# Half of the gate products moved into the attention stage, with q, k and the differences of v read as split pairs from DRAM

## The chip, the cores and the metric

The kernel runs on one core of a Trainium2 chip. The metric is the device time of one execution in microseconds (us); lower is better.

## The reference, cut to what matters

One decoder layer on x [2048, 1024], float32. Everything below works on one projection of the normalised input; the change touches its last 24 tiles of 128 columns (the gates) and the stick-breaking attention.

```python
h = layer_norm(x)
proj = h @ w_in                       # 40 tiles of 128 columns: 16 for the mixers, 24 gates
h_a, bg_a, cg_a, q, k, v, u_c, v_c, gate_logits = split(proj)
y_a = short_conv_mixer(h_a, bg_a, cg_a)                    # 3 taps along the sequence
# attention, 4 heads x 64, per block of queries, strictly causal:
z = q_blk @ k.T * 64 ** -0.5
log_not = where(strict, -softplus(z), 0.0)
a = where(strict, exp(log_sigmoid(z) + sum of log_not over the later keys), 0.0)
y_b = a @ v
y_c = spatial_gating(gelu(u_c), gelu(v_c))                 # chunks of 128, LN over v_c
gates = sigmoid(gate_logits + b_gate)
merged = sum over i of gates[:, :, i] * (branches[i] @ w_br[i])
h = layer_norm(ALPHA * h + merged @ w_o)
h = layer_norm(ALPHA * h + moe_ffn(h))                     # 16 experts, top 2
```

## The kernel before, in words

The program is a row of stages, each a block in which the five engines run their own in-order instruction lists and meet only through semaphores. A stage begins on every engine when all engines, SyncE (SP) included, have ended the one before. Each float32 product is made of three passes: an operand is split in a high part, which ScalarE (ACT) copies out, and a low part, the difference, which VectorE (DVE) or GpSimd (POOL) makes, and TensorE (PE) multiplies high by high, high by low and low by high.

- **norm_and_project** (tiles named np_): LayerNorm, transposes of h into hT_hi and hT_lo, and the first 16 column tiles of the projection. A tile of 128 columns is four **units** of 512 tokens; a unit is `product_unit`, 8 x 3 matmuls 512 wide, which ACT then evacuates and SP stores to DRAM (projT_scratch). SP loads the next weight tile (w_raw), ACT and DVE split it.
- **gates_and_local_mixers** (gm_): the other 24 tiles, 96 units, each evacuated with a sigmoid (gm_out). Four accumulators, so PE can be three units ahead of ACT. Between the units lie the convolution (DVE), and for each of 16 chunks the gating mixer: transposes of gelu(v_c) and v (gm_vc_ps, gm_v_ps), statistics (DVE), the power -0.5, a scale and a shift (POOL: gm_mv, gm_vn), a small product (gm_fT). The chunk is handed on over `turned`, `normed`, `vn_done`, `mixed`. v goes to DRAM in natural layout (v_scratch).
- **Presplit** runs beside it: the experts' gate and up weights are loaded in 32 chunks [128, 1024] (ps_raw), ACT copies the high part (`high_chunk`, L126), POOL makes the low part (L132), issues the store of the pair (L134) and the load of the next chunk (L119) (`low_chunk`). There is one ps_raw and one ps_pair. `SPLITS` gives 1, 1, 1, 1, 2, 2 chunks to the six weight tiles of a pass.
- **attention** (at_): 40 **groups** (head, 512 queries, 512 keys), the keys of a block of queries from the last part to the first, the first group of a block being the diagonal one. 16 blocks, 16 diagonal groups. For each 128 queries of a group: `scores` (two matmuls into at_z_ps), `survive` (ACT: sigmoid of -z into at_s), on diagonal groups `mask` (POOL), `scan` (DVE: running product from the last key to the first, which starts from the result of the group before). Then `turn` (16 transposes of the group, 10 on a diagonal one, into at_t_ps), `high` (ACT, at_b_hi), `low` (DVE, at_b_lo), `values` (two matmuls per 128 keys into at_y_ps, with the differences of neighbouring rows of v as the weights, at_dv). At the end of a block ACT copies the lower half of at_y_ps, DVE adds the halves, POOL adds the last row of v and SP stores it. q, k and v of a head come raw from DRAM, each twice (q and k in both halves of the partitions, v also one row later); ACT splits q and k (L885, L886), POOL makes their low parts (L805, L809) and the differences (L817, L821).
- **merge_branches** (mb_): the three branch products, gated. Its weights w_br are loaded by SP during the attention stage.
- Then mix_out, the dispatch, and the experts.

The order around the change is written out by hand in the loops of each engine: step s of the attention loop gives PE the scores of group s, the turns of group s - 2 and the values of group s - 3.

## Time and profile before

| | us |
|---|---|
| median of 3 runs | 2211.96 |
| lowest and highest | 2211.47, 2213.04 |
| the profiled execution | 2211.9 |
| its span in the profile | 2210.4 |
| first gate product to the last | 428.1 to 979.2 |
| first score product to the last values product | 1004.3 to 1332.8 |
| first product of merge_branches | 1345.7 |

A row of the timeline begins with the start in us from the span's start, then the busy time, the engine and the line; in square brackets stands the idle time of the engine before the instruction and what ended it. PEld is the weight load of TensorE, which overlaps its products. A row of the windows view gives for each engine the busy time, with the instructions in parentheses. The end of a product is modelled (a product 512 wide is shown as 0.39 us long though the next begins 0.23 us after it), so distances between starts are used here, not durations.

### The profile page before, as it was taken

To read this page: it belongs to the slowest core of one execution; us is meant where nothing else is said; L and a number is where in the kernel's file an instruction comes from. 1 tells how busy PE (TensorE), PEld (TensorE's weight loads), DVE (VectorE), ACT (ScalarE), POOL (GpSimd) and SP (SyncE) were. 2 spreads that over 40 slices of the span, in tenths; PEclk is the share of its full clock that TensorE was granted. 3 is DMA by queue.
4 is the path that set the end of the run, shared out by engine and by line. 5 is a ranking of instruction groups with operands and counts; after the bars stand their busy time and mean duration, and the time that the engine had idled before them with its cause. 6 is when DMAs were issued, how large, how long until landed. Compare 5 with 4: busy or idle time off the path is not lost. (4 is left out here: it accounts for less than half of the span.)

```text
span 2210.4 us, 25926 instructions
## 1 busy us (share of the span) xinstructions
PE 1883.4 (85%) x8520; PEld 1501.4 (68%) x8521; DVE 804.0 (36%) x1167; ACT 502.0 (23%) x734; POOL 616.1 (28%) x520
## 2 busy tenths in 40 slices
PE   3799999999999999970777776884999909999996
PEld 3688888787878788750666665663888806677663
DVE  6700000021110211100899996666333222333232
ACT  1211111122322323211566552002111101111010
POOL 5500000022222222222554520000444441444343
PEclk9899999999999999995889998997999859999998
DMA  6622212354645546444222006897333264515410
GB/s 218 209 69 74 76 66 76 103 188 157 243 163 198 212 155 246 159 173 114 63 65 58 14 10 195 259 269 221 105 114 115 94 256 167 205 42 201 161 55 29
DMA packets 143094, 309.51 MB, mean 140 GB/s; under 512 B 36924, under 2 KB 55996, under 8 KB 134204
## 3 DMA queue, kind: packets, MB, share of 16 engines
q1 hardware_dynamic: 127548, 238.98, 33.1%
q0 software_dynamic: 15488, 69.81, 9.0%
q8 instruction: 31, 0.51, 0.1%
q14 instruction: 27, 0.22, 0.0%
HBM read 190.11 MB, written 120.21 MB: 140 GB/s over the span
## 5 line engine op out<-in xcount | busy, mean ns | idle before, releaser
L57 DVE TENSOR_TENSOR w_lo<-w_raw,w_hi 128x1024 fp32r<-128x1024 f32 x41 | 54.7, 1334 | 690.8 <-ACT w_hi L51 690.5
L65 PE MATMUL gm_acc<-hT_hi,w_hi 128*128 128x512 f32 x768 | 301.5, 393 | 4.5 <-ACTq L542 4.5
L66 PE MATMUL gm_acc<-hT_lo,w_hi 128*128 128x512 f32 x768 | 299.5, 390 | 0.0
L67 PE MATMUL gm_acc<-hT_hi,w_lo 128*128 128x512 f32 x768 | 299.5, 390 | 0.0
L1022 DVE TENSOR_TENSOR_SCAN at_s<-at_s 128x512 f32<-128x512 f32 (+3 forms) x160 | 184.4, 1208 | 87.2 <-POOL at_s L828 86.9
L65 PE MATMUL np_acc<-hT_hi,w_hi 128*128 128x512 f32 (+1 forms) x512 | 203.3, 397 | 3.5 <-DVE hT_lo L318 2.5
L67 PE MATMUL np_acc<-hT_hi,w_lo 128*128 128x512 f32 (+1 forms) x512 | 201.7, 394 | 0.0
L66 PE MATMUL np_acc<-hT_lo,w_hi 128*128 128x512 f32 (+1 forms) x512 | 201.7, 394 | 0.0
L65 PEld LDWEIGHTS gm_acc<-hT_hi,w_hi 128*128 128x128 f32 x768 | 144.5, 188 | 35.2 <-ACTq L542 4.9
L67 PEld LDWEIGHTS gm_acc<-hT_hi,w_lo 128*128 128x128 f32 x768 | 144.4, 188 | 30.2
L66 PEld LDWEIGHTS gm_acc<-hT_lo,w_hi 128*128 128x128 f32 x768 | 144.7, 188 | 29.5
L554 ACT ACTIVATE gm_out<-gm_acc,gm_b_gate 128x512 f32<-128x512 f32 x96 | 66.1, 689 | 371.6 <-PE gm_acc L67 371.5
L132 POOL TENSOR_TENSOR ps_pair<-ps_raw,ps_pair 128x1024 fp32r<-128x1024 f32 x32 | 76.7, 2397 | 219.7 <-ACT ps_pair L126 219.7
L1889 PE MATMUL ex_y<-dn_raw,ex_hT_sb 128*128 x304 | 133.7, 593 | 1.2 <-DVE ex_o L1912 1.2
L1854 PE MATMUL ex_gu<-gu_w,ex_xT_hi 128*128 x304 | 128.2, 422 | 5.1 <-DVE ex_xT_lo L1902 5.1
L953 PE MATMUL at_z_ps<-at_k,at_q_hi 128*128 128x512 f32 (+3 forms) x160 | 69.3, 436 | 72.0 <-POOL at_k L809 65.7
L1422 PE MATMUL mo_out<-mo_w_hi,mo_m_hi 128*128 128x512 f32 x256 | 103.5, 404 | 24.4 <-DVE mo_m_lo L1382 24.4
L1856 PE MATMUL ex_gu<-gu_w,ex_xT_hi 128*128 x304 | 120.1, 395 | 0.0
L1855 PE MATMUL ex_gu<-gu_w,ex_xT_lo 128*128 x304 | 119.9, 394 | 0.0
L65 PEld LDWEIGHTS np_acc<-hT_hi,w_hi 128*128 128x128 f32 x512 | 97.6, 191 | 25.0 <-issue 3.5
L1202 PE MATMUL mb_acc<-mb_y_hi,mb_w_hi 128*128 128x512 f32 x192 | 79.6, 415 | 39.6 <-DVE mb_part L1177 26.9
L67 PEld LDWEIGHTS np_acc<-hT_hi,w_lo 128*128 128x128 f32 x512 | 97.6, 191 | 20.9
(195 smaller groups left out, 3259.9 us busy)
## 6 DMA issues: line engine op xcount, KB each, us to landing
ex_split_scratch<-ps_pair POOLq DMA_DIRECT2D x32, 1024.0 KB, 5.1
gu_w<-ex_split_scratch SPq DMA_DIRECT2D x32, 1024.0 KB, 9.3
mb_gate<-projT_scratch SPq DMA_DIRECT2D x36, 768.0 KB, 8.8
projT_scratch<-gm_out SPq DMA_DIRECT2D x96, 256.0 KB, 2.5
w_raw<-w_in_in SPq DMA_DIRECT2D x42, 512.0 KB, 3.8
ps_raw<-gu_w_in POOLq DMA_DIRECT2D x33, 512.0 KB, 6.4
projT_scratch<-np_out SPq DMA_DIRECT2D x64, 256.0 KB, 2.4
np_x<-x_in SPq DMA_DIRECT2D x18, 512.0 KB, 3.4
```

The source lines that it names most:

```text
L65: nc.tensor.matmul(out, w_hi[:, b, w], hT_hi[:, k, x], start=k == 0, stop=False)
L66: nc.tensor.matmul(out, w_hi[:, b, w], hT_lo[:, k, x], start=False, stop=False)
L67: last = nc.tensor.matmul(out, w_lo[:, b, w], hT_hi[:, k, x], start=False, stop=k == KT - 1)
L132: ps.nc.gpsimd.tensor_tensor(ps.pair[:, 1], ps.raw[:], f32(ps.pair[:, 0]), ALU.subtract).then_inc(ps.low, 1)
L953: nc.tensor.matmul(out, q_hi[:, slot, rows], k_st[:, slot, keys], start=True, stop=False)
L1022: nc.vector.tensor_tensor_scan(x, x, x, start, ALU.mult, ALU.min).then_inc(scanned, 1)
L1202: nc.tensor.matmul(out, w_hi[:, ik, c], y_hi[:, b, ik], start=k == 0, stop=False)
L1422: nc.tensor.matmul(o, m_hi[:, b, k], w_hi[:, k, x], start=k == 0, stop=False)
L1854: nc.tensor.matmul(gu_ps[:, c], xT_hi[:, i], w(0, cols), start=i == 0, stop=False)
L1855: nc.tensor.matmul(gu_ps[:, c], xT_lo[:, i], w(0, cols), start=False, stop=False)
L1856: last = nc.tensor.matmul(gu_ps[:, c], xT_hi[:, i], w(1, cols), start=False, stop=i == GUC - 1)
L1889: last = nc.tensor.matmul(y[:, c], hT_sb[:, e], w.rearrange("p o n -> p (o n)"), start=e == 0, stop=e == EG - 1)
```

## The change

What it does, stage by stage:

- norm_and_project: 28 of the 32 chunks of the presplit are made here, four for each pair of column tiles, one behind every second unit (ACT behind the evacuation of units 1 and 3 of a tile, POOL in a loop of its own).
- gates_and_local_mixers: 12 of the 24 gate tiles, 48 units. The four passes are written out, 12 units in each, with the transposes of a chunk ahead of unit 2, 4, 6, 8 of a pass (`turn_at`) and its small product ahead of unit 5, 7, 9, 11 (`mix_at`). POOL makes the differences of v's columns before the transposes, and what is stored is the pair of high and low part of each difference (dv_scratch). One split is made for each of the 12 tiles: a chunk of the experts, then q and k in 8 chunks (to qk_split_scratch), then the last three of the experts. The loads of a pass are issued in the pass before; for the first pass they stand ahead of the loads of the small constants.
- attention_and_gates: PE runs the other 12 gate tiles, 48 units in quarters of 6 products, between the attention's own work: 8 quarters before the first step, then 4 or 5 in each of 41 steps (`due`), one in each of four slots and the fifth at the end. The turns and values of a group come one step after its scores. q, k and the differences are loaded as pairs of high and low part. There are 2 score buffers for 3, 6 buffers at_s for 12, 3 turn buffers of 512 columns for 2 of 1024, 2 pairs at_b for 4 of twice the width, one at_y for two, and 2 gate accumulators. POOL issues the stores of y.
- merge_branches: SP loads w_br here, ahead of its first loads of y and of the gates.

```diff
+                with pool.Fori(EARLY // 2, GATES // 2) as j:
+                    for i in range(4):
+                        n = 4 * (j - EARLY // 2) + i
+                        low_chunk(pool, ps, n, n + 1)
...
+                            if t % 2 == 1:
+                                high_chunk(act, ps, 4 * (j - EARLY // 2) + 2 * b + t // 2)
...
-    SPLITS = (1, 1, 1, 1, 2, 2)
-    split_of = lambda q, i, x: sum(SPLITS) * q + sum(SPLITS[:i]) + x
+    UNITS = PER * TT
+    turn_at = {2 + 2 * k: k for k in range(CH)}
+    mix_at = {5 + 2 * k: k for k in range(CH)}
...
+        def split_source(n):
+
+            x = n - FIRST_QK
+            return qk_rows[x // 2, x % 2] if 0 <= x < QK_CHUNKS else ps.src[n if x < 0 else n - QK_CHUNKS]
+
+        def split_target(n):
+
+            x = n - FIRST_QK
+            return qk_split[x] if 0 <= x < QK_CHUNKS else ps.dst[n if x < 0 else n - QK_CHUNKS]
...
+                load_v(0)
+                load_conv(0)
                 sp.dma_start(bg[:], b_gate).then_inc(small_loaded, 16)
                 sp.dma_start(wsT[:], sg_w).then_inc(small_loaded, 16)
...
+                        if v == UNITS - 2 and q + 1 < TT:
+                            load_v(q + 1)
+                            load_conv(q + 1)
...
-                pool.wait_ge(ps.loaded, 16 * (N_CHUNKS + 1))
+                for q in range(TT):
+                    difference(q)
+                    for k in range(CH):
+                        normalise(CH * q + k)
+                        if k < PER:
+                            split(PER * q + k)
+                pool.wait_ge(ps.stored, 16 * (N_CHUNKS + QK_CHUNKS + 1))
...
+                        if t == 1:
+                            high_chunk(act, ps, FIRST_QK - 1 + g)
+                        if v == 0:
+                            act.wait_ge(v_loaded, 32 * q + 32)
+                            nc.scalar.activation(vcT[:], vcT[:], ACT.Gelu_apprx_tanh).then_inc(gelu_v, 1)
+                        if v == 2:
+                            act.wait_ge(u_loaded, 16 * q + 16)
+                            nc.scalar.activation(uT[:], uT[:], ACT.Gelu_apprx_tanh).then_inc(gelu_u, 1)
...
-    Z = 3
-    R = 12
-    RT = 4
-    RC = 2
+    Z = 2
+    R = 6
+    TB = 3
+    RB = 2
+    KS = 5
+    QS = 2
+    GB = 2
+    QUARTERS = 4
+    AHEAD = 8
...
+    FIRST = GATES + LOCAL_GATES
+    UNITS = TT * (COLS - FIRST)
+    TOTAL = QUARTERS * UNITS
+    STEPS = G + 2
+    due = lambda s: AHEAD + (TOTAL - AHEAD) * s // (G + 1) if s <= G + 1 else TOTAL
+    finished = lambda s: range(due(s) // QUARTERS, due(s + 1) // QUARTERS)
...
+                def load_k(x):
+                    h, kb = divmod(x, PARTS)
+                    if x >= KS:
+                        sp.wait_ge(z_done, QT * (last_use[x - KS] + 1))
+                    for part in range(2):
+                        sp.dma_start(f32(k_sb[part * DH:(part + 1) * DH, x % KS]), qk_part(K, h, kb, part)
+                                     ).then_inc(k_loaded[x % KS], 16)
...
+                def take_y(x):
+                    h = x // PARTS
+                    r, other = head_rows(h), head_rows(h + 1)
+                    act.wait_ge(av_done, QT * (last_of[x] + 1))
+                    act.wait_ge(consts, 1)
+                    if x > 0:
+                        act.wait_ge(y_stored, 16 * x)
+                    nc.scalar.copy(y_sb[r], y_ps[other]).then_inc(y_copied, 1)
...
+                for s in range(STEPS):
+                    if s >= 2 and s - 2 in last_of:
+                        take_y(last_of.index(s - 2))
+                    turn_group = s - 1 if 1 <= s <= G else None
+                    if turn_group is not None:
+                        for k in range(3):
+                            high(QT * turn_group + k)
+                    if s < G:
...
+                        high(QT * turn_group + 3)
+                    for u in finished(s):
+                        gate_unit(u)
+                    if s + 1 < G:
+                        for j in range(2):
+                            survive(QT * (s + 1) + j)
...
+                    while quarter[0] < upto:
+                        u, part = divmod(quarter[0], QUARTERS)
+                        m, t = FIRST + u // TT, u % TT
+                        if part == 0:
+                            if t == 0:
+                                pe.wait_ge(w_split, m + 1)
+                            if u >= GB:
+                                pe.wait_ge(evacuated, u - GB + 1)
+                        ks = range(KT // QUARTERS * part, KT // QUARTERS * (part + 1))
+                        op = product_unit(nc, acc[:, u % GB], w_hi, w_lo, hT_hi, hT_lo, m % 2, part_cols(t), ks)
+                        if part == QUARTERS - 1:
+                            op.then_inc(product_done, 1)
+                        quarter[0] += 1
...
+                for s in range(STEPS):
+                    here = due(s + 1) - due(s)
+                    slot = lambda i: gates(due(s) + min(i, here))
+                    turning = 1 <= s <= G
+                    if turning:
+                        for k in range(3):
+                            turn(QT * (s - 1) + k)
+                    if s < G:
+                        scores(QT * s + 2)
+                    slot(1)
+                    if turning:
+                        values(QT * (s - 1))
+                        turn(QT * (s - 1) + 3)
+                    if s < G:
+                        scores(QT * s + 3)
+                    slot(2)
+                    if turning:
+                        values(QT * (s - 1) + 1)
+                    slot(3)
+                    if turning:
+                        values(QT * (s - 1) + 2)
+                    slot(4)
+                    if s + 1 < G:
+                        scores(QT * (s + 1))
+                    if turning:
+                        values(QT * (s - 1) + 3)
+                    if s + 1 < G:
+                        scores(QT * (s + 1) + 1)
+                    gates(due(s + 1))
...
+                    if s < G:
+                        scan(QT * s)
+                    if turning:
+                        low(QT * (s - 1))
+                        low(QT * (s - 1) + 1)
+                    if s < G:
+                        scan(QT * s + 1)
+                    if turning:
+                        low(QT * (s - 1) + 2)
+                    if s < G:
+                        scan(QT * s + 2)
+                    if turning:
+                        low(QT * (s - 1) + 3)
+                    if s < G:
+                        scan(QT * s + 3)
...
+                sp.dma_start(w_raw[:], w_br).then_inc(w_loaded, 16)
```

POOL in the second pass of gates_and_local_mixers. Before, in the third and fourth tile of a pass (gm_mv is the power, gm_vn scale and shift, ps_pair the split):

```order
L529 TENSOR_TENSOR gm_mv<-gm_mv,gm_half 128x1
L530 REGISTER_ALU
L531 TENSOR_TENSOR gm_vn<-gm_vn,gm_g 128x256
L533 TENSOR_TENSOR gm_vn<-gm_vn,gm_b 128x256
L131 REGISTER_ALU
L132 TENSOR_TENSOR ps_pair<-ps_raw,ps_pair 128x1024
L134 ISA
L134 DMA ex_split_scratch<-ps_pair 128x2048
L119 ISA
L119 DMA ps_raw<-gu_w_in 128x1024
```

And in the change, the third chunk of the pass, the third split, the fourth chunk and the first work of the next pass:

```order
L573 TENSOR_TENSOR gm_mv<-gm_mv,gm_half 128x1
L575 TENSOR_TENSOR gm_vn<-gm_vn,gm_g 128x256
L577 TENSOR_TENSOR gm_vn<-gm_vn,gm_b 128x256
L583 TENSOR_TENSOR ps_pair<-ps_raw,ps_pair 128x1024
L586 DMA qk_split_scratch<-ps_pair 128x2048
L588 DMA ps_raw<-projT_scratch 128x1024
L573 TENSOR_TENSOR gm_mv<-gm_mv,gm_half 128x1
L575 TENSOR_TENSOR gm_vn<-gm_vn,gm_g 128x256
L577 TENSOR_TENSOR gm_vn<-gm_vn,gm_b 128x256
L561 COPY gm_vT<-v_last 128x2
L563 COPY v_last<-gm_vT 128x2x4
L568 TENSOR_TENSOR gm_vT<-gm_vT 128x2x512
```

Chunks and splits alternate as before, but there are four chunks to three splits, and the fourth chunk's work stands behind the third split, whose high part ACT makes after unit 9 of 12.

SP at the start of the same stage. Before:

```order
L466 DMA gm_b_gate<-b_gate_in 128x24
L467 DMA gm_wsT<-sg_w_in 128x512
L469 DMA gm_bias<-sg_b_in 64x128 x4
L471 DMA gm_g<-sg_ln_g_in 128x256
L472 DMA gm_b<-sg_ln_b_in 128x256
L473 DMA gm_cw<-conv_w_in 128x6
```

In the change:

```order
L496 DMA gm_vcT<-projT_scratch 128x2x512
L497 DMA gm_vT<-projT_scratch 128x2x512
L505 DMA gm_conv_u<-projT_scratch 128x2x512
L505 DMA gm_conv_c<-projT_scratch 128x2x512
L505 DMA gm_conv_b<-projT_scratch 128x2x512
L514 DMA gm_b_gate<-b_gate_in 128x24
L515 DMA gm_wsT<-sg_w_in 128x512
L517 DMA gm_bias<-sg_b_in 64x128 x4
L519 DMA gm_g<-sg_ln_g_in 128x256
L520 DMA gm_b<-sg_ln_b_in 128x256
L521 DMA gm_cw<-conv_w_in 128x6
```

The five large loads now stand ahead of the nine small ones, on the last of which ACT, DVE and POOL wait.

PE within the attention loop, away from its ends. Before (at_z_ps scores, at_t_ps turns, at_y_ps values):

```order
L970 MATMUL at_t_ps<-ident,at_s 128x128 x8
L992 MATMUL at_y_ps<-at_b_hi,at_dv 128x512
L992 MATMUL at_y_ps<-at_b_lo,at_dv 128x512
L992 MATMUL at_y_ps<-at_b_hi,at_dv 128x512
L992 MATMUL at_y_ps<-at_b_lo,at_dv 128x512
L953 MATMUL at_z_ps<-at_k,at_q_hi 128x512
L954 MATMUL at_z_ps<-at_k,at_q_lo 128x512
```

In the change, from the start of a step (at_acc is a gate unit's accumulator):

```order
L1023 MATMUL at_t_ps<-ident,at_s 128x128 x12
L1013 MATMUL at_z_ps<-at_k,at_q 128x512
L1014 MATMUL at_z_ps<-at_k,at_q 128x512
L68 MATMUL at_acc<-hT_hi,w_hi 128x512
L69 MATMUL at_acc<-hT_lo,w_hi 128x512
L70 MATMUL at_acc<-hT_hi,w_lo 128x512
L68 MATMUL at_acc<-hT_hi,w_hi 128x512
L69 MATMUL at_acc<-hT_lo,w_hi 128x512
L70 MATMUL at_acc<-hT_hi,w_lo 128x512
L1036 MATMUL at_y_ps<-at_b_hi,at_dv 128x512
L1036 MATMUL at_y_ps<-at_b_lo,at_dv 128x512
L1023 MATMUL at_t_ps<-ident,at_s 128x128 x4
```

Six gate products stand between the turns of a group and the first of its values, and again between each of the next ones.

## Rows read from the trace of the kernel before

**Rows 1.** Windows: gates, attention, merge. Window, length, PE, PEld, DVE, ACT, POOL, PEclk, DMA share, GB/s.

```profile
428.00:979.30 551.30, 544.57 (x2496) 445.09 (x2496) 94.29 (x156) 151.37 (x190) 143.09 (x142) 1.00 0.55 191
1004.20:1332.80 328.60, 222.97 (x1184) 185.83 (x1184) 270.79 (x287) 170.15 (x321) 138.64 (x118) 0.84 0.22 50
1345.70:1521.00 175.30, 142.25 (x576) 112.34 (x576) 121.07 (x177) 18.71 (x17) 0.00 (x0) 0.94 0.89 256
```

**Rows 2.** Waits of PE from 980 to 1350: total, times, longest.

```profile
PE at_z_ps L953 <- POOL at_k L809: 65.7, 2, 40.7
...
PE mb_acc L1202 <- DVE mb_y_lo L1154: 12.7, 1, 12.7
```

**Rows 3.** Timeline of ACT: two neighbouring evacuations of gate units.

```profile
653.00 0.69 ACT L554 ACTIVATE gm_out<-gm_acc,gm_b_gate 128x512 f32<-128x512 f32 x1 [3.82 <-PE gm_acc L67]
658.44 0.69 ACT L554 ACTIVATE gm_out<-gm_acc,gm_b_gate 128x512 f32<-128x512 f32 x1 [4.75 <-PE gm_acc L67]
```

**Rows 4.** Groups by line and shape, 980 to 1345: busy us, mean ns, idle before.

```profile
L1022 DVE TENSOR_TENSOR_SCAN at_s<-at_s 128x512 f32<-128x512 f32 x112 | 147.6, 1367 | 0.1
L970 PE MATMUL at_t_ps<-ident,at_s 128*128 128x128 f32 x544 | 77.8, 286 | 19.2 <-issue 19.1
...
L900 ACT ACTIVATE at_s<-at_z_ps 128x512 f32<-128x512 f32 x112 | 65.1, 624 | 17.2 <-PE at_z_ps L954 17.0
...
...
L992 PE MATMUL at_y_ps<-at_b_hi,at_dv 128*128 128x512 f32 x112 | 50.3, 449 | 39.4 <-issue 39.4
...
L1027 DVE TENSOR_TENSOR at_b_lo<-at_t_ps,at_b_hi 128x512 fp32r<-128x512 f32 x16 | 10.6, 661 | 0.0
L1041 DVE TENSOR_TENSOR at_y<-at_y_ps,at_y_low 64x512 f32<-64x512 f32 x16 | 10.5, 659 | 4.4 <-DMA yT_scratch<-at_y 2.3 <-ACT at_y_low L925 2.0
...
L908 ACT CAST at_b_hi<-at_t_ps 128x512 fp32r<-128x512 f32 x16 | 9.4, 585 | 19.3 <-PE at_t_ps L970 19.3
L925 ACT COPY at_y_low<-at_y_ps 64x512 f32<-64x512 f32 x16 | 9.3, 583 | 13.0 <-PE at_y_ps L992 12.7
```

**Rows 5.** Timeline of PE: after a wait of 1.74 us, and after 3.89 us.

```profile
1247.20 1.06 PE L970 MATMUL at_t_ps<-ident,at_s 128*128 128x128 f32 x8 [1.74 <-issue]
1248.02 0.48 PE L953 MATMUL at_z_ps<-at_k,at_q_hi 128*128 128x512 f32 x1
...
1182.37 0.76 PE L992 MATMUL at_y_ps<-at_b_hi,at_dv 128*128 128x512 f32 x1 [3.89 <-issue]
1189.69 0.47 PE L992 MATMUL at_y_ps<-at_b_hi,at_dv 128*128 128x512 f32 x1
```

**Rows 6.** Timeline of DVE: four scans 512 wide in one row.

```profile
1313.49 4.80 DVE L1022 TENSOR_TENSOR_SCAN at_s<-at_s 128x512 f32<-128x512 f32 x4
```

**Rows 7.** Timeline of POOL: a chunk's power and shift, a load's issue, two splits.

```profile
663.33 0.56 POOL L529 TENSOR_TENSOR gm_mv<-gm_mv,gm_half 128x1 f32<-128x1 f32 x1 [9.84 <-DVE gm_mv L647]
...
665.37 0.74 POOL L533 TENSOR_TENSOR gm_vn<-gm_vn,gm_b 128x256 f32<-128x256 f32 x1
...
695.46 2.40 POOL L132 TENSOR_TENSOR ps_pair<-ps_raw,ps_pair 128x1024 fp32r<-128x1024 f32 x1 [7.24 <-ACT ps_pair L126]
...
699.13 0.56 POOL L119 DMA_DIRECT2D ps_raw<-gu_w_in  x1
706.51 2.39 POOL L132 TENSOR_TENSOR ps_pair<-ps_raw,ps_pair 128x1024 fp32r<-128x1024 f32 x1 [6.82 <-ACT ps_pair L126]
```

**Rows 8.** Timeline: starts of three stages on ACT and PE.

```profile
435.15 1.28 ACT L51 ACT_TABLE_LOAD   x1 [10.94 <-DMA gm_cw<-conv_w_in]
...
1004.25 0.47 PE L953 MATMUL at_z_ps<-at_k,at_q_hi 128*128 128x128 f32 x1 [25.02 <-POOL at_k L809]
```

**Rows 9.** DMA issues by tile: KB each, median us from issue to landing.

```profile
projT_scratch<-gm_out SPq DMA_DIRECT2D x96, 256.0 KB, 2.5
...
w_br_raw<-w_br_in SPq DMA_DIRECT2D x1, 3072.0 KB, 10.6
...
gm_conv_b<-projT_scratch SPq DMA_DIRECT2D x4, 512.0 KB, 11.3
```

700 lines of the change are left out of this document (321 added, 379 removed).

## The prediction

> **What bounds the kernel now.** I read the windows first. While the 24 gate tiles are made PE is busy in 544.6 of 551.3 us at the full clock, 2.4 GHz; in the attention stage it is busy in 223 of 328.6 us with DVE busy in 271, and the clock granted is 0.84 on average, which means that part of it ran at 1.2 GHz [rows 1]. So one stage is bound by PE and the next by DVE, and the change puts work of the first beside the second. The waits of PE show two places more: 65.7 us for the low part of k, in two waits, and 12.7 us at the start of merge_branches [rows 2]. These stages follow each other without overlap, so every us saved between the first gate product (428.1) and the first of merge_branches (1345.7) is a us of the run. That stretch is 551.2 + 25.1 + 328.5 + 12.9 = 917.7 us.
>
> **Prices of PE.** Two evacuations stand 5.44 us apart [rows 3]: that is a unit of 24 products, 0.227 us each. Eight turns take 1248.02 - 1247.20 = 0.82 us, 0.103 each [rows 5].
>
> **norm_and_project.** It gets 28 splits, each a copy on ACT, 2.4 us on POOL and two DMA issues. PE gets nothing; the cover is the slack of the four accumulators. The chain load, copy, low part, store and next load has one buffer. Where two splits followed directly it took 706.51 - 695.46 = 11.05 us, against 10.88 for two units [rows 3, 7]. A lag of 0.17 x 28 = 5 us builds up, less than three units, so PE hardly stops for it, but the last split ends the stage: POOL needs 699.13 + 0.56 - 695.46 = 4.2 us behind ACT [rows 7]. I take +4, between 0 (the loads land sooner beside fewer transfers) and +12 (the whole lag and tail).
>
> **gates_and_local_mixers.** 96 units are 522 of the 551 us; 29 are the mixers' products and waits, and stay. 48 units: 261 + 29 = 290. Two waits are new:
> - The first pass. The constants used to be there at 435.15, 7 us after the first product, and ACT began with a table load of 1.28 us [rows 8]. Now five loads of 512 KB stand ahead of them; a load behind such a batch landed after 11.3 us [rows 9]. I take the constants at 14 us. ACT then loads a table, splits a weight tile, evacuates unit 0, loads another table and makes the gelu, some 5.5 us, and PE, which wants the gelu after two units (10.9 us), waits till 19.5: 8 us. Bounds: 1 (constants at 7) and 13 (7 + 11.3).
> - The fourth chunk of each pass. On POOL it stands behind the third split, which needs ACT's copy after unit 9. POOL is free 6.3 us after that unit's end (evacuation, copy, 4.2 us); the power, DVE's step, scale and shift take 665.37 + 0.74 - 663.33 = 2.8 [rows 7]. That is 9.1 us after unit 9, and PE asks after one unit, 5.4. It waits 3.7 us, four times: 15. Bounds 0 and 20.
>
> After a wait of 3.89 us a product stood at 1182.37, and PE came back to full pace by 1189.69; after 1.74 us there was no loss [rows 5]. The first costs up to half of 7.3 us. I add 10 for the five waits (0 to 17). Phase: 290 + 8 + 15 + 10 = 323 (290 to 335).
>
> **The gap to the attention.** Before, 25.0 us [rows 8]: the last split and the reload behind it, then q and k loaded and split by ACT and POOL. Now the last split stands two units before the end, and q and k come split. Left: an evacuation and its store, 0.7 + 2.5 us [rows 3, 9], the last store of y_c behind it, some 3, then six loads, issued at about 0.6 each, the last landing some 3 us later by the nearest small transfer, the 2.5 of rows 9: 12 us (8 to 16).
>
> **The attention stage.** Gates 48 x 5.44 = 261.1. Scores: 112 queries' tiles 512 wide [rows 4] and, for 16 diagonal groups, widths of 128, 256 and 384, 69,632 columns, twice: 272 products of 512, 61.7 us. Values the same, 61.7. Turns 544 x 0.103 = 55.8 [rows 4]. PE: 440 us. DVE has scans (1.2 us at 512 when POOL is quiet [rows 6], 1.37 on average [rows 4]), lows of 0.66 for each 128 keys where one did 256, y and 12 weight tiles: some 300. So PE becomes the bound if nothing chains it to the others. A full step: turns 1.6, scores 1.8, values 1.8, 4.5 quarters 6.1: 11.3 us. The longest chain across engines in a step: PE reaches the second values after 6.1 us (turns, two scores, two quarters, a first values), ACT's copy 0.6, DVE's low 0.66 and last scan 1.2 [rows 4, 6] with 0.1 to 0.2 for each hand-over end at 9.0. So 2.3 us are spare. The spare is missing where a block of queries ends: ACT copies half of y (0.58) behind its last sigmoid (0.6), DVE adds (0.66), scans (1.2), makes the low part (0.66) [rows 4]: 4.1 us from the step's start, and PE asks for that low part after 2.7 (9 turns, scores, a quarter). It waits 1.4 us, 15 times: 21. These waits lie nearer to 1.74 than to 3.89, so no loss of clock is counted. Stage: 461 (440 to 500). The cover of ACT and DVE is the gate work; without it the chain of 9 us would be the step.
>
> In the queues: SP's loads of k and q for a block stand behind waits for a gate unit's evacuation, at most a step late, and are wanted one step later, so I count nothing; POOL's masks stand behind the last add of y and its DMA issue, 2 us, once per block, inside the 15 waits.
>
> **The start of merge_branches.** Now w_br (3072 KB, 10.6 us alone [rows 9]) is loaded here ahead of y. The 12.9 us before the first product [rows 2] become 12.9 + 12 + 2 for y's store by POOL's queue: 27 (18 to 32). PE's later work there is unchanged.
>
> **Sum.** 323 + 12 + 461 + 27 = 823 for 917.7: -95; with +4 of the first stage, -91. The profiled execution took 2211.9, its span 2210.4, and the median is 2211.96, so the difference carries over: 2121 us. The terms' bounds give 756 to 883 with 0 to +12, 2050 to 2189; they will not all fall on one side.
>
> **Rivals.**
> - None of the new waits matters (other loads land early, POOL is ahead): 290 + 12 + 440 + 27 = 769, -149 + 4: 2067. For it: PE kept its pace with mixers between units before [rows 1]. Against: the fourth chunk's order is fixed. 0.13 for 2055 to 2090.
> - The short buffers tie the engines together (two score tiles, two at_b pairs): hand-overs make each step 1 us longer, 2160. For it: ACT's in-order list holds a gate evacuation ahead of two sigmoids. Against: 2.3 us spare. 0.16 for 2150 to 2207.
> - Slower: the same mechanism with more than 91 / 40 = 2.3 us per step beyond what is counted; at 4 us it is 2121 + 160 = 2281. It decides when the chain passes 13.6 us, with 9.0 worked out. 0.04.
> - The clock: short waits at the block ends and hand-overs bring 1.2 GHz. In the gates stage, with four accumulators in turn, the clock was 1.00; in the attention 0.84 [rows 1], where waits of 3.9 us came before slow products [rows 5]. If half of the 461 us of work ran at 1.2 GHz it would cost 230 us: 2351. It turns slower from 91 us of work at half pace. 0.03.
> The Trainium skill, TensorE: Matmul & The Clock Gate, section "A second HAM failure mode: psum-queue depth-cycling", says that a kernel of 512-wide products which went round its accumulators idled between groups often enough for the clock to swing between its levels. By that rule this rival would be the likeliest, since the change goes round two gate, two score and three turn accumulators; the trace disagrees for the gates stage (1.00).
> - The gates are not really beside the attention: the order of PE shows them interleaved, so 0.01.
>
> **Chances.** The forecast (2090 to 2150) 0.63, the rivals as above. A measurement can tell 0.2%, about 4.4 us. Faster 0.91, same 0.02, slower 0.07. Range 2065 to 2175, which leaves out some 0.05 below and 0.14 above.
>
> **What would show it.** First gate product to last about 323 us, with a wait of 8 us ahead of the third unit, and four of 3.7 before a small product, released by POOL's shift. Attention: PE busy over 90%, clock near 1.00, DVE about two thirds, waits of PE on at_b_lo at block ends only, first score to last value 461. Merge: first product some 20 us after its stage begins. The prediction is wrong if PE waits in every step, if the clock there is below 0.95, or if POOL's split delays norm_and_project by more than 12 us.

## The result and the profile after

| | before | after | predicted |
|---|---|---|---|
| median of 4 runs each, us | 2212.29 (2211.47 to 2213.04) | 2118.82 (2118.4 to 2119.38) | 2121 (2065 to 2175) |
| ratio | | 0.9576 [0.9564, 0.9588] | |
| span of the profiled execution | 2210.4 | 2117.9 | |
| first gate product | 428.1 | 438.6 | + 4 |
| gates phase (first gate product to the last) | 551.2 | 310.6 | 323 |
| gap to the first score product | 25.1 | 12.5 | 12 |
| first score product to the last product of the stage (values before, a gate product after) | 328.5 | 471.6 | 461 |
| from there to the first product of merge_branches | 12.9 | 23.0 | 27 |
| from there to the end | 864.7 | 861.6 | the same |

The middle four rows give 817.7 us for 917.7 (823 predicted). With +10.5 ahead of them and -3.1 behind, the span is 92.5 us shorter.

Windows of the kernel after; the columns are those of [rows 1]. The last one is norm_and_project with the splits beside it:

```profile
438.60:749.20 310.60, 293.81 (x1344) 236.01 (x1344) 84.54 (x160) 90.48 (x112) 84.33 (x95) 0.96 0.55 188
761.70:1236.80 475.10, 459.84 (x2336) 383.25 (x2336) 280.46 (x347) 204.87 (x395) 64.48 (x95) 1.00 0.25 76
1256.30:1431.60 175.30, 143.11 (x576) 114.26 (x576) 121.87 (x177) 17.72 (x16) 0.00 (x0) 0.90 0.88 262
118.00:422.00 304.00, 304.00 (x1341) 251.89 (x1342) 34.73 (x14) 73.64 (x96) 94.30 (x81) 1.00 0.62 210
```

In the attention stage PE is now busy in 97% of the window at a granted clock of 1.00, where it was busy in 68% at 0.84 [rows 1]. DVE has 280 us of work in 475. The stage changed its bound from DVE to PE, which the runs with more work on DVE below confirm. In norm_and_project PE is busy in every us of the window, so 28 splits beside it cost it nothing there.

Waits of PE in the kernel after: total, times, longest.

```profile
PE mb_acc L1283 <- DVE mb_y_lo L1235: 22.9, 1, 22.9
PE mb_acc L1283 <- DVE mb_part L1258: 22.2, 8, 6.2
PE gm_acc L68 <- ACTq L609: 15.7, 1, 15.7
PE at_z_ps L1013 <- DMA at_k<-qk_split_scratch: 12.3, 1, 12.3
PE gm_fT L650 <- POOL gm_vn L577: 12.2, 4, 3.2
PE at_y_ps L1036 <- DVE at_b_lo L1091: 11.3, 9, 1.8
PE gm_vc_ps L663 <- ACT gm_vcT L626: 4.6, 1, 4.6
```

Four waits of the prediction are there by name: the fourth chunk's shift (four times), the gelu of the first pass, the low part at block ends, the first load of k. The 65.7 us for POOL's low part of k [rows 2], 25.0 of them in the gap and 40.7 inside the attention, are gone.

**The fourth chunk of a pass**, timeline of DVE, ACT, POOL and PE after. The statistics of the chunk are ready at 502.96 (L719). POOL's next instruction is the third split, which waits for ACT's copy (L129), behind the evacuation at 507.58:

```profile
502.81 0.15 DVE L719 TENSOR_SCALAR gm_mv<-gm_mv 128x1 f32<-128x1 f32 x1
...
507.58 0.69 ACT L620 ACTIVATE gm_out<-gm_acc,gm_b_gate 128x512 f32<-128x512 f32 x1 [5.61 <-PE gm_acc L70]
508.16 1.04 ACT L129 CAST ps_pair<-ps_raw 128x1024 fp32r<-128x1024 f32 x1
...
509.28 2.40 POOL L583 TENSOR_TENSOR ps_pair<-ps_raw,ps_pair 128x1024 fp32r<-128x1024 f32 x1 [17.38 <-ACT ps_pair L129]
...
513.12 0.58 POOL L573 TENSOR_TENSOR gm_mv<-gm_mv,gm_half 128x1 f32<-128x1 f32 x1
...
516.08 1.02 PE L650 MATMUL gm_fT<-gm_wsT,gm_vn 128*64 128x128 f32 x8 [3.18 <-POOL gm_vn L577]
```

The chunk was ready 10.2 us before POOL took it up, and PE lost 3.18 us. Then the clock: timeline of PE behind that wait.

```profile
518.91 0.63 PE L69 MATMUL gm_acc<-hT_lo,w_hi 128*128 128x512 f32 x1
519.33 0.54 PE L70 MATMUL gm_acc<-hT_hi,w_lo 128*128 128x512 f32 x1
519.71 0.39 PE L68 MATMUL gm_acc<-hT_hi,w_hi 128*128 128x512 f32 x1
519.94 0.39 PE L69 MATMUL gm_acc<-hT_lo,w_hi 128*128 128x512 f32 x1
```

Starts are 0.42 to 0.43 us apart up to 519.33 and 0.23 from 519.71: 1.2 GHz for 3.6 us behind a wait of 3.2 (the granted clock from 516.08 to 519.71 is 0.53), which costs half of it, 1.8 us. This fourth chunk costs PE some 5 us, of which its wait is 3.2.

**The end of norm_and_project**, timeline of POOL after:

```profile
426.51 2.33 POOL L135 TENSOR_TENSOR ps_pair<-ps_raw,ps_pair 128x1024 fp32r<-128x1024 f32 x1 [6.74 <-ACT ps_pair L129]
429.50 0.55 POOL L137 DMA_DIRECT2D ex_split_scratch<-ps_pair  x1 [0.66 <-POOL ps_pair L135]
430.13 0.56 POOL L122 DMA_DIRECT2D ps_raw<-gu_w_in  x1
438.42 0.10 POOL L590 MEMSET gm_half<- 128x1 f32 x1 [7.73 <-POOLq L199]
```

The last product of the stage begins at 422.54, the last split 4 us later, and then POOL stands for 7.73 us between its last DMA issue and the next stage. The prediction counted the split and its issues, not this. The reload issued at 430.13 lands 5.6 us after its issue. Line L122, 425 to 440:

```profile
DMA to landing us min/median/max: 5.6/5.6/5.6
```

That is 435.74, and the next stage begins 2.68 us later.

### The profile page after: what moved, and what is told of

It is laid out like the page before. It is cut to its first block and busy times, and to the rows that moved or that the text cites. A ratio compares the mean times of both kernels' runs of the same rounds, so it can differ in the third digit from the quotient of the medians.

```text
span 2117.9 us, 25191 instructions
## 1 busy us (share of the span) xinstructions
PE 1868.4 (88%) x8520; PEld 1490.7 (70%) x8521; DVE 825.2 (39%) x1230; ACT 502.5 (24%) x754; POOL 569.9 (27%) x529
## 5 line engine op out<-in xcount | busy, mean ns | idle before, releaser
L60 DVE TENSOR_TENSOR w_lo<-w_raw,w_hi 128x1024 fp32r<-128x1024 f32 x40 | 68.0, 1699 | 454.3 <-ACT w_hi L54 454.3
L68 PE MATMUL gm_acc<-hT_hi,w_hi 128*128 128x512 f32 x384 | 157.5, 410 | 15.7 <-ACTq L609 15.7
L69 PE MATMUL gm_acc<-hT_lo,w_hi 128*128 128x512 f32 x384 | 153.5, 400 | 0.0
L70 PE MATMUL gm_acc<-hT_hi,w_lo 128*128 128x512 f32 x384 | 152.6, 397 | 0.0
L68 PE MATMUL at_acc<-hT_hi,w_hi 128*128 128x512 f32 x384 | 152.0, 396 | 0.0
L70 PE MATMUL at_acc<-hT_hi,w_lo 128*128 128x512 f32 x384 | 151.5, 394 | 0.0
L69 PE MATMUL at_acc<-hT_lo,w_hi 128*128 128x512 f32 x384 | 151.4, 394 | 0.0
L135 POOL TENSOR_TENSOR ps_pair<-ps_raw,ps_pair 128x1024 fp32r<-128x1024 f32 x28 | 66.9, 2388 | 210.0 <-ACT ps_pair L129 210.0
L1091 DVE TENSOR_TENSOR at_b_lo<-at_t_ps,at_b_hi 128x512 fp32r<-128x512 f32 (+3 forms) x160 | 93.3, 603 | 72.7 <-ACT at_b_hi L941 72.5
L1283 PE MATMUL mb_acc<-mb_y_hi,mb_w_hi 128*128 128x512 f32 x192 | 80.2, 418 | 45.1 <-DVE mb_y_lo L1235 22.9
L941 ACT CAST at_b_hi<-at_t_ps 128x512 fp32r<-128x512 f32 (+3 forms) x160 | 79.7, 526 | 148.2 <-PE at_y_ps L1036 128.9
```

What stands on the lines that cost most here:

```text
L68: nc.tensor.matmul(out, w_hi[:, b, w], hT_hi[:, k, x], start=k == 0, stop=False)
L69: nc.tensor.matmul(out, w_hi[:, b, w], hT_lo[:, k, x], start=False, stop=False)
L70: last = nc.tensor.matmul(out, w_lo[:, b, w], hT_hi[:, k, x], start=False, stop=k == KT - 1)
L941: nc.scalar.copy(b_hi[:, u % RB, left(u):NT], t_ps[:, u % TB, left(u):NT]).then_inc(high_done, 1)
L1091: nc.vector.tensor_tensor(b_lo[:, u % RB, left(u):NT], t_ps[:, u % TB, left(u):NT], f32(b_hi[:, u % RB, left(u):NT]), ALU.subtract).then_i ...
L1283: nc.tensor.matmul(out, w_hi[:, ik, c], y_hi[:, b, ik], start=k == 0, stop=False)
```

## The experiments

All start from the changed kernel.

**Is the lag of the splits the price at the end of norm_and_project?** The high part one unit earlier:

```diff
-                            if t % 2 == 1:
+                            if t % 2 == 0:
                                 high_chunk(act, ps, 4 * (j - EARLY // 2) + 2 * b + t // 2)
```

> The last product of norm_and_project stood at 422.5 us in the changed kernel and the first gate product at 438.6, 15.9 us apart where the kernel before had 4.4. Here ACT's copy for each of the 28 splits stands behind units 0 and 2 of a tile instead of 1 and 3, so every split starts one unit (5.4 us) sooner. Theory: the tail of the last split (copy, low part, store, reload, 13 us from ACT's copy to the next stage) ends the stage; the gap shrinks by 5.4 us to 10 or 11, and the run takes 2113 to 2114. Rival: the splits lag behind PE because one buffer's chain is longer than two units; then the last split starts at the same time as before, the gap stays near 16 and the time at 2119.

2120.1 us (2117.6 to 2121.05), ratio 0.9591 [0.9575, 0.9607]; the first gate product stands at 438.1, for 438.6. On POOL the first split begins at 124.57, for 130.83 in the change, and the last at 426.04, for 426.51. So the start gained 6.3 us and the splits lost it again: 27 intervals of 11.17 us for 10.95, with ACT waiting for the load of ps_raw in both. The averages hide two parts. With the earlier copies ACT's wait for the load grows from 0.7 to 7.9 us over the first 13 intervals, which are 11.5 us on average: there the chain through the one buffer is the bound. After that they are 10.9 on average, the time of two units (10.88). In the change the first three are 12.2, 11.2 and 11.0 us and the others 10.89, with a wait of 1.6 to 1.8 us each time: it keeps PE's pace almost from the start. So the rival is right as to the end, which stays, but the chain is longer than two units only at first. Why it is 11.5 us there, and what holds it at PE's pace later, was not settled. Nothing was won by asking ACT sooner.

**What holds the stage's end?** The last reload of ps_raw is issued at the start of the next stage:

```diff
...
+                last = 2 * (GATES - 2)
+                for n in range(last - 4, last):
+                    low_chunk(pool, ps, n, n + 1 if n + 1 < last else None)
...
                 nc.gpsimd.memset(vT[:, :, 0:1], 0.0).then_inc(halo_done, 1)
+                load_chunk(pool, ps, FIRST_QK - 1)
```

> The last reload of the split buffer, which GpSimd issued at 430.1 us at the end of norm_and_project, is issued at the start of the next stage instead. In the changed kernel the next stage began only at 438.4, 7.7 us after that issue. Theory: a stage's end waits for what GpSimd's queue has under way; without the load only the store of 429.5 is left, so the gap of 15.9 us shrinks by 0.6 to 3 us. Rival: the end waits for GpSimd's instructions alone and the rest is a fixed cost of the loop's end; then it shrinks by the 0.6 us of the issue. If the store decides, nothing more than 0.6 is won either, and the landing of the store in the trace will stand at the stage's start.

One execution: 2118.87 us, span 2117.0. Timeline of POOL with the load moved:

```profile
429.11 0.55 POOL L137 DMA_DIRECT2D ex_split_scratch<-ps_pair  x1 [0.30 <-POOL ps_pair L135]
435.83 0.09 POOL L594 MEMSET gm_half<- 128x1 f32 x1 [6.17 <-POOLq L200]
...
436.39 0.56 POOL L122 DMA_DIRECT2D ps_raw<-gu_w_in  x1 [0.39 <-issue]
```

The store of 429.11 lands after 4.1 us. Line L137, 420 to 440:

```profile
DMA to landing us min/median/max: 4.1/4.1/4.1
```

The next stage begins 2.6 us earlier than in the change, and again 2.6 us behind the last landing of POOL's transfers (433.19), which is now the store's. In the run below where the store is issued last, the stage begins 2.67 us behind its landing (459.35 and 462.02). So the stage's end waits for the later of the two, whichever it is. The gates phase gave the gain back: 313.3 us for 310.6, with 6.0 us of waiting for the gelu in place of 4.6.

**The fourth chunk's work ahead of the third split**:

```diff
-                        if k < PER:
+                        if k < PER - 1:
                             split(PER * q + k)
+                    split(PER * q + PER - 1)
```

> GpSimd works on the fourth chunk of each pass ahead of the third split. Theory: the four waits of PE for gm_vn before the small product (12.2 us in all) are the price of that order and vanish; with the slow products behind them the phase from first to last gate product falls from 310.6 to 292 to 298 us, the run to 2101 to 2107. Rival: the waits only shift to the third split and to the differences of the next pass behind it, which stand later now; then PE waits at the transposes instead and the phase stays above 305.

2107.95 us (2107.22 to 2108.55), ratio 0.9535 [0.9519, 0.9551]: 10.9 us less than the change. Waits of PE in this kernel:

```profile
PE gm_vc_ps L664 <- DVE gm_vn L727: 5.5, 3, 2.5
PE gm_vc_ps L664 <- ACT gm_vcT L627: 5.5, 1, 5.5
```

and POOL in the same place as above:

```profile
502.62 0.15 DVE L720 TENSOR_SCALAR gm_mv<-gm_mv 128x1 f32<-128x1 f32 x1
...
502.85 0.55 POOL L573 TENSOR_TENSOR gm_mv<-gm_mv,gm_half 128x1 f32<-128x1 f32 x1 [11.15 <-DVE gm_mv L720]
```

The four waits on POOL's shift are gone, the power follows the statistics after 0.08 us. Three smaller ones take their place, one in each later pass, at the transposes of its third chunk: they need gm_vc_ps, which DVE frees with its step on the chunk before (L727). The phase is 298.5 us for 310.6: 12.1 us less, of which waits are 12.2 + 4.6 - 5.5 - 5.5 = 5.8, and the rest agrees with products that no longer run at 1.2 GHz (clock 0.98 for 0.96, 6 us of 310.6). Phase and time lie just above the 292 to 298 and the 2101 to 2107 expected, since part of the waits did shift as the rival said.

**The constants ahead of the five large loads**:

```diff
-                load_v(0)
-                load_conv(0)
                 sp.dma_start(bg[:], b_gate).then_inc(small_loaded, 16)
...
                 sp.dma_start(cw[:], conv_w).then_inc(small_loaded, 16)
+                load_v(0)
+                load_conv(0)
```

> In the first pass the nine small constants are issued ahead of the five large loads, as in the kernel before. Theory: ACT starts 6 us sooner (25.2 us idle before its first copy in the changed kernel), the wait of 4.6 us for the gelu at the first transposes vanishes, and the run gains 4 to 6 us: 2113 to 2115. Rival: the gelu and the differences then wait for the large loads, which land that much later, and the wait stays: 2117 to 2120.

2113.57 us (2111.65 to 2114.26), ratio 0.9558 [0.9542, 0.9574]: 5.3 us less. The wait for the gelu is gone from PE's list and the phase takes 305.6 us. In the change the constants were there at 451.67, 13 us after the first product:

```profile
451.67 1.05 ACT L54 CAST w_hi<-w_raw 128x1024 fp32r<-128x1024 f32 x1 [25.24 <-DMA gm_cw<-conv_w_in]
```

**Where does the gain of the whole change come from?** All 24 gate tiles in the gates phase again, still 12 splits, everything else as in the change:

```diff
-LOCAL_GATES = 12
+LOCAL_GATES = 24
...
-                        if t == 1:
-                            high_chunk(act, ps, FIRST_QK - 1 + g)
+                        if v in (1, 5, 9):
+                            high_chunk(act, ps, FIRST_QK - 1 + 3 * q + v // TT)
...
-    AHEAD = 8
+    AHEAD = 0
```

> All 24 gate tiles are computed in gates_and_local_mixers, none beside the attention; the rest of the change stays (pairs from DRAM, splits, short buffers, the same step order). Theory: the interleaving is what pays. The gates phase grows by 48 units, 262 us, to some 570; the attention stage without gates is bound by the chain across engines, 9 us a step by the prediction's working, 360 us (330 to 380), where it took 472 with them; the run takes 2118.8 + 262 - 112 = 2269 (2240 to 2290), slower than the kernel before. Rival: the split pairs and the shorter start are the gain and the interleaving adds little; then the attention runs in under 230 us and the time is under 2140.

2222.02 us, ratio to the kernel before 1.0034 [1.0019, 1.0049]; one of the ten executions took 8058.49 us, which nothing on record explains, and is not in the ratio. The profiled execution was the fastest, 2216.2. Windows of its gates phase and its attention, then the wait of PE that is largest in the latter:

```profile
438.50:1010.80 572.30, 553.72 (x2496) 451.04 (x2496) 98.08 (x171) 133.92 (x171) 84.87 (x96) 0.98 0.39 133
1023.30:1333.00 309.70, 236.89 (x1184) 173.59 (x1184) 262.22 (x335) 161.15 (x335) 75.63 (x94) 0.93 0.20 58
```

```profile
PE at_y_ps L1037 <- DVE at_b_lo L1092: 67.4, 88, 2.8
```

Without the interleaving the gain is gone: the theory is right in that, but its 2269 us and its attention of 360 were too long. Beside this kernel the change has a gates phase 261.7 us shorter and an attention 161.9 longer: 99.8 us of the gate products take up time in which PE waits or runs slow in this one. The rest of the change, taken as a whole (the split pairs, the splits in norm_and_project, the short buffers, the shorter step order, w_br behind the attention), is worth nothing. It isn't nothing in each part. Against before, the profiled execution has +10.4 ahead of the phase, +21.1 in it, -12.6 in the gap, -18.8 in the attention, +10.1 at the merge and -6 behind, +4.3 in sum. In the attention 40.7 us of waiting for POOL's low part of k fell away, and 67.4 us for at_b_lo came. Left open is what the pairs from DRAM would have gained alone, with the long buffers and the old order; by these terms it may be some of the 93 us, and no run has it.

A step of the attention without gates takes 309.7 / 40 = 7.75 us on average, waits included.

**How much room has DVE?** Two, and then six, dead statistics (128 x 512, 0.68 to 0.69 us each, and with the semaphore between them 0.70 to 0.72 from one start to the next) behind the last scan of every step; nobody waits for them but what follows them on DVE:

```diff
                     if s < G:
                         scan(QT * s + 3)
+                        for _ in range(2):
+                            dve.wait_ge(extra_done, done)
+                            nc.vector.bn_stats(extra[:], f32(hT_hi[:, 0, 0:NT])).then_inc(extra_done, 1)
+                            done += 1
```

> VectorE gets 2 more instructions at the end of each of the 40 steps (a statistic over 512 columns of hT_hi, 0.68 us each where the kernel makes them, 1.4 us a step, 56 us in all), which nothing uses. Theory: the attention stage is bound by TensorE and VectorE's chain has 2.3 us to spare in a step; the stage of 471.6 us grows by at most 12 us (where a block ends). Rival: the chain through the two at_b buffers is already the bound in most steps; then it grows by 40 to 56 us.

> VectorE gets 6 more of these instructions in each step, 4.1 us. Theory: 4.1 is 1.8 more than the spare 2.3, so the stage grows by 40 x 1.8 = 72 us (50 to 100), most of it in waits of TensorE for at_s or at_b_lo. Rival: the spare is larger than 4 us, since the scans and low parts overlap with waits of VectorE; then it grows by less than 25. If the chain was the bound all along it grows by over 150.

Two: 2119.48 us (2115.82 to 2123.26), ratio 0.9568 [0.9535, 0.96], attention 472.0 us for 471.6: 1.4 us more in each step cost nothing. Six, one execution: 2153.78 us, attention 504.4. Its window and its wait:

```profile
762.30:1266.70 504.40, 467.80 (x2336) 383.89 (x2336) 436.27 (x586) 203.81 (x393) 63.13 (x94) 0.99 0.23 71
```

```profile
PE at_y_ps L1038 <- DVE at_b_lo L1093: 36.0, 30, 3.4
```

Six take 4.2 us by their durations (0.694 x 6) and 4.3 by their distances. In 40 steps that is 167 to 173 us, and the stage grew by 32.8: (167 - 32.8) / 40 = 3.4 us of each step were spare on average, not the 2.3 of the theory, which expected 50 to 100 us more; nor is the spare above 4 us, as the rival had it. DVE is then busy in 86% of the stage.

**The waits at the block ends.** DVE makes the first low part ahead of the first scan there:

```diff
-                    if s >= 2 and s - 2 in last_of:
+                    ends = s >= 2 and s - 2 in last_of
+                    if ends:
                         sum_y(last_of.index(s - 2))
+                    if ends and turning:
+                        low(QT * (s - 1))
                     if s < G:
                         scan(QT * s)
                     if turning:
-                        low(QT * (s - 1))
+                        if not ends:
+                            low(QT * (s - 1))
                         low(QT * (s - 1) + 1)
```

> In the 15 steps behind the end of a block of queries VectorE makes the first low part right after adding y, ahead of the scan it did before it. The changed kernel has 9 waits of TensorE for at_b_lo, 11.3 us in all (expected were 15 of 1.4 us). Theory: the scan (1.2 us) stands in that chain; the waits fall to under 2 us and the attention stage from 471.6 to about 461 us, the run to 2108 to 2110. Rival: ACT's copy of y behind its last sigmoid is what ends last, then at most 3 us are won and the time is 2115 to 2119.

2109.19 us (2107.02 to 2110.2), ratio 0.9532 [0.9515, 0.955], 9.6 us less. Timeline of DVE at one block end, first in the change, then here:

```profile
905.28 0.69 DVE L1097 TENSOR_TENSOR at_y<-at_y,at_y_ps 64x512 f32<-64x512 f32 x1 [3.63 <-ACT at_y L950]
906.00 1.28 DVE L1087 TENSOR_TENSOR_SCAN at_s<-at_s 128x512 f32<-128x512 f32 x1
907.32 1.15 DVE L1091 TENSOR_TENSOR at_b_lo<-at_t_ps,at_b_hi 128x512 fp32r<-128x512 f32 x2
```

```profile
902.39 0.69 DVE L1097 TENSOR_TENSOR at_y<-at_y,at_y_ps 64x512 f32<-64x512 f32 x1 [3.63 <-ACT at_y L950]
903.11 0.69 DVE L1091 TENSOR_TENSOR at_b_lo<-at_t_ps,at_b_hi 128x512 fp32r<-128x512 f32 x1
903.72 1.56 DVE L1087 TENSOR_TENSOR_SCAN at_s<-at_s 128x512 f32<-128x512 f32 x1
```

In the change the values product behind 907.32 waited 1.33 us; here the wait is 0.5 us once in the whole stage, which takes 460.3 us. The scan lost its first place and nobody noticed: it has the spare time.

**The weights of merge_branches in four parts**, loaded between the first gates' tiles, each with a semaphore of its own:

```diff
-                sp.dma_start(w_raw[:], w_br).then_inc(w_loaded, 16)
...
+                load_w(0)
                 load_y(0)
-                for m in range(4):
-                    load_gates(0, m)
+                load_gates(0, 0)
+                load_w(1)
+                load_gates(0, 1)
...
-                act.wait_ge(w_loaded, 16)
                 for i in range(WP):
+                    act.wait_ge(w_parts[i], 16)
```

> w_br is loaded in four parts of 256 columns, the first ahead of y, the others between the loads of the gates, and ACT waits for each part on its own. Theory: the first product of merge_branches waits for 3 MB ahead of y; with a quarter of it ahead the 22.9 us before that product fall by 7 to 9 and the run to 2110 to 2113. Rival: the stage is bound by transfers for its whole length (DMA share 0.88), so the bytes put off delay the gates' loads and the time stays at 2117 to 2120.

2126.6 us (2123.36 to 2127.91), ratio 0.9603 [0.957, 0.9635]: 8 us slower than the change. Waits of PE in it:

```profile
PE mb_acc L1292 <- DVE mb_part L1267: 30.4, 8, 10.7
PE mb_acc L1292 <- DVE mb_y_lo L1244: 17.7, 1, 17.7
```

Theory and rival (2117 to 2120) were both too low. The first product comes 5.2 us sooner (17.7 for 22.9) and the later waits take 8.2 us more (30.4 for 22.2); from the first product to the end it is 11.5 us more (873.1 for 861.6). Two causes are possible, and no run parts them. The stage of the change moves 262 GB/s at a DMA share of 0.88 (last but one of its windows above), so what is moved to the front of the queue is missing behind it. And the parts are cut finer: from the last product of the attention on, in 200 us, there are 26,501 packets for 24,188, of which 4,556 for 1,480 are under 2 KB; a part of 768 KB landed after 12.6 us (median), where the whole 3072 KB took 10.1.

**The reload of a split issued ahead of its store**, with the copies of the first experiment:

```diff
+    load_chunk(pool, ps, ahead)
     pool.dma_start(ps.dst[bass.ds(n, 1)].rearrange("o p h n -> p (o h) n"), f32(ps.pair[:])).then_inc(ps.stored, 16)
-    load_chunk(pool, ps, ahead)
```

> As e1 (splits behind units 0 and 2), and in each split of norm_and_project GpSimd issues the reload ahead of the store. e1 changed nothing: its splits stood on average 11.17 us apart (from 124.57 to 426.04, 27 intervals), more than the 10.88 us of two units, so the start 6.3 us earlier was lost again by the end. Theory: the chain copy, low part, issues, landing is the bound; with the load issued 0.6 us sooner it needs 10.5, the splits keep pace with PE, the last one stands at 420 instead of 426, and the gap of 16 us before the first gate product shrinks to 10 or 11; the run 2112 to 2114. Rival: load and store in the queue at once slow each other, the period stays above 11 us and nothing is won (2118 to 2120).

2144.71 us (2143.54 to 2146.49), ratio 0.9692 [0.9674, 0.9711]: 26 us slower than the change, 25 slower than the first experiment. Timeline of POOL and ACT there:

```profile
380.53 0.56 POOL L122 DMA_DIRECT2D ps_raw<-gu_w_in  x1 [0.66 <-POOL ps_pair L135]
381.15 0.55 POOL L138 DMA_DIRECT2D ex_split_scratch<-ps_pair  x1
388.73 1.05 ACT L129 CAST ps_pair<-ps_raw 128x1024 fp32r<-128x1024 f32 x1 [9.42 <-DMA ex_split_scratch<-ps_pair]
```

ACT waits for the store now (the one ps_pair must be free), and the store came later: its median landing is 6.5 us, for 5.4 in the change, and the load's 5.2 for 6.0. The splits stand 12.0 us apart on average, the last at 449.34. With the store first ACT waits for the load, with the load first for the store: the order of the two decides which of them the chain runs through, and the store is the later here. The theory (2112 to 2114) and the rival (2118 to 2120) were both too low, and the first gate product stood at 462.2.

**The edits together.** First with the reload ahead:

> All at once: splits earlier and reload first, the fourth chunk ahead of the third split, constants first, the low part first at the ends of blocks. The single effects by the theory: 5, 11 (measured in e3), 5 (measured in e4), 10. If they add, the run takes 2118.8 - 31 = 2088 (2083 to 2094). If the stages ahead merely shift the waits, less: 2095 to 2105.

2113.89 us (2110.98 to 2119.62), ratio 0.9559 [0.9541, 0.9578]. That is outside both the 2083 to 2094 of the theory and the 2095 to 2105 of the rival. The gates phase is 288.1 us and the attention 461.3, so the three gains add; the first gate product at 464.8, late as in the run before (462.2), takes them back. Without that edit:

> The three edits that gained alone, together, and the splits of norm_and_project left as they were: the fourth chunk's statistics ahead of the third split, the constants ahead of the large loads, the first low part ahead of the scan where a block ends. They gained 10.9, 5.3 and 9.6 us alone in the medians, in different waits. Theory: they add, 2118.8 - 25.8 = 2093 us; the gates phase takes 288 to 292 us, first score to last values product 460 to 462, the first gate product stands at 438 to 439 again. Rival: part of the gain is given back, since a gates phase 20 us shorter brings the last split and the loads of the attention closer together: gap of 20 us or more in place of 12.5, and 2100 us or more.

2090.54 us (2086.88 to 2091.69), ratio to before 0.944 [0.9427, 0.9453], 28 us faster than the change. First gate product 439.5, phase 291.7, gap 12.5, attention 460.6, and 23.0 to the merge. Windows of these two stages:

```profile
439.50:731.20 291.70, 287.27 (x1344) 230.31 (x1344) 82.94 (x160) 90.65 (x112) 84.54 (x96) 0.99 0.58 200
743.70:1204.30 460.60, 459.45 (x2336) 383.18 (x2336) 280.81 (x346) 204.39 (x393) 51.63 (x94) 1.00 0.25 77
```

The rival of this run, a gap that grows to 20 us, did not come: it is the same 12.5.

## Why the prediction held, and where its steps missed

The sum of the stretch is 5 us off and the time 2, but that is less a proof of each term than of errors of both signs.

- **The mechanism was right.** PE's idle and slow time in the attention is what the change fills. With the gates apart the rest of the change, as a whole, is worth nothing (1.0034), and 99.8 us are the worth of the interleaving. What the split pairs could do without it was not run.
- **norm_and_project, "+4": missed, +10.5**, inside its bounds. PE paid nothing within the stage, as predicted. The step that failed is the tail: 4.2 us behind ACT's last copy was the time to the last issue, and the transfers behind it were left out. POOL waits 7.73 us more for the landing of its transfers, and with the last reload taken away still 6.17. The lag of the splits was to be 5 us and is 1.9: 27 intervals of 10.95 from 130.83 to 426.51 against 10.88, nearly all of it in the first three. So the tail is mis-sized by more than the sum shows: from the last product of the stage to the first gate product it is 16.1 us, for 4.9 before.
- **Gates phase, 323 predicted, 310.6.** The fourth chunk's waits were 3.7 x 4 = 15, measured 12.2, and removing them gave 12.1 us, clock included. The gelu was 8, measured 4.6: the constants landed 13 us after the first product for 14 assumed. The clock was 10 for the five waits, and behind them 17.5 us run at 1.2 GHz, which costs 8.8; 6.1 us more at the start of the stage, behind the idle 15.7 us, cost 3.0, some 12 in all (a mean of 0.96 says the same). The term that was mis-sized most is the 29 us of "products and waits" of the mixers that were to stay: PE's busy time less the products and the clock, 293.8 - 261 - 12, leaves 21. Most of the other 8 of the 29 are waits of the kernel before (551.3 - 544.6 = 6.7 [rows 1]), which the change no longer has; the prediction kept them and counted the new waits beside them.
- **The gap, 12: right**, 12.5, by the release it names (the load of k).
- **Attention, 461 predicted, 471.6: two terms missed against each other.** The waits at the block ends were to be 15 x 1.4 = 21 and are 9 of 1.26, 11.3. PE's own work was to be 440 and is 460. From the starts of its products, gate products are 268.8 us for 261.1, scores 72.1 for 61.7, values 65.2 for 61.7, turns 53.7 for 55.8. One piece of it, timeline of PE after:

```profile
1001.27 0.60 PE L1023 MATMUL at_t_ps<-ident,at_s 128*128 128x128 f32 x4
1001.63 0.48 PE L1013 MATMUL at_z_ps<-at_k,at_q 128*128 128x512 f32 x1
1001.94 0.40 PE L1014 MATMUL at_z_ps<-at_k,at_q 128*128 128x512 f32 x1
1002.17 0.39 PE L68 MATMUL at_acc<-hT_hi,w_hi 128*128 128x512 f32 x1
1002.40 0.40 PE L69 MATMUL at_acc<-hT_lo,w_hi 128*128 128x512 f32 x1
```

The score product behind the turns holds PE for 0.31 us (1001.94 - 1001.63; 0.315 is the mean of 63 such places), and a gate product takes 0.233 us on average instead of 0.227, what ends a run of them and the slow start of the stage included. It is the mixing and not the stage: ahead of the first turns, from 765.3 to 774.9, the gate products of this same stage stand 0.227 apart, and in the gates phase of the change 0.23 and more over the first ten or so behind a chunk's transposes and 0.227 from then on. The prediction took the price of a product from a stretch with nothing between products. Why mixing costs this at a clock of 1.00 was not settled.
- **The chain of 9.0 us and 2.3 spare: too long.** The spare is 3.4 us in a step that is 11.3 on average between the first turns of neighbouring groups, as predicted, so the chain is some 8 us. A part is a slip in the sum: turns 1.6, two scores 0.9, two quarters 2.7 and a first values 0.45 are 5.7, not 6.1. The rest may be the hand-overs, each put at its longest. That "without it the chain of 9 us would be the step" doesn't follow either: the 9.0 hold two quarters of gate products, 2.7 us, that fall away with the gates. The step without gates is 7.75 us, and says nothing of the 9.0. So the rival of short buffers, which needed all of 2.3 us, had more against it than was thought; two more DVE instructions per step cost 0.
- **The merge, 27: measured 23.** The price of w_br was taken at its time alone plus 2 for the store of y; 10.1 us came in sum for the 14 assumed.
- **The rivals.** None of the new waits matters (2067): wrong, they cost 28 us, as the last kernel shows at 2090.5 with most of them gone. The clock (2351): this rival didn't come. PE waits 11.7 us in the attention and the granted clock is 1.00; with six more DVE instructions per step and 30 waits, 36 us, it is 0.99. The Trainium skill, TensorE: Matmul & The Clock Gate, section "A second HAM failure mode: psum-queue depth-cycling", tells of a kernel that goes round its PSUM banks in each iteration, idles briefly between groups of products, and has the clock swing between its two levels. This kernel goes round two gate, two score and three turn accumulators, and the trace disagrees with what the prediction read out of that rule: clock 1.00. The idling that the rule names was absent, with 11.7 us in 471.6.

## What to carry to other kernels

Where one stage is bound by TensorE and the next by VectorE, the worth of interleaving them is the idle and slow time of TensorE in the second: here 262 us of products left the first stage, the second grew by 162, and some 100 are won. Work it out from that, and count the price of products in the mixed order, not in the pure one. After such a move look for the in-order queues that a moved step now stands in: one split on POOL ahead of a chunk's short steps cost 11 us, five loads ahead of nine small ones 5, a scan ahead of a low part 10, and none of the three needed anything but another order. Here the chain through one buffer wasn't shortened by asking sooner, and changing the order of its two transfers made it longer. The landing of what POOL issued last was part of its stage's length.

## What the runs showed of the hardware

- A wait of 3.18 us of PE was followed by 3.6 us at 1.2 GHz; waits up to 1.8 us in the attention of the change left the clock at 1.00. Nine short waits cost their 11.3 us and no more; four of 3 us cost 12.2 and some 6.6 in clock.
- The length of a wait alone doesn't tell what the clock does. In the last kernel a wait of 1.98 us before 549.72 was followed by 3.9 us at a granted clock of 0.57, with products 0.43 us apart; in the kernel with the fourth chunk first one of 2.46 us at the same transposes was followed by full pace (1.00 from 555.9 to 560.0), and with six more DVE instructions one of 3.06 us too (1.00 from 1163.77 on).
- Where POOL has transfers under way at a stage's end, the next stage begins 2.6 to 2.7 us behind the last landing: in the change the load of 512 KB (435.74, 438.42), with the load moved away the store of 1 MB (433.19, 435.83), with the order changed the store again (459.35, 462.02).
- A store of 1 MB issued 0.6 us behind a load of 512 KB on POOL's queue landed after 6.5 us (5.4 in the other order), the load after 5.2 (6.0), all medians of the whole run.
- Where an add of y on POOL (128 x 512) and a scan on DVE overlap in the change and in the kernel with the low part first, the one that starts second is the longer. In the change the add at 793.48, 0.16 us into a scan of 1.27, takes 1.95 us. With the low part first the add at 792.96 takes 1.04, as it does where no scan runs, and the scan that begins at 793.41 takes 1.67. By what they hold each other up was not tested.
